# The last LayerNorm of a two-layer decoder trunk: part of the mean's sum on TensorE, another order of subtractions and variance, another split of the multiplications, and more, smaller stores

### Which function is being tuned?

```python
def _ln(x, g, b):
    xf = x.astype(jnp.float32)
    mu = jnp.mean(xf, -1, keepdims=True)
    var = jnp.mean(jnp.square(xf - mu), -1, keepdims=True)
    y = (xf - mu) * lax.rsqrt(var + LN_EPS) * g.astype(jnp.float32) + b.astype(jnp.float32)
    return y.astype(x.dtype)

def _layer(x, ...):                       # two such layers
    z = x @ w_in                          # 2048 -> 3584
    ...                                   # attention, gated convolution, pooling
    x = _ln(DEEPNORM_ALPHA * x + mix, ln1_g, ln1_b)
    up_ext = jnp.concatenate([ffn_prev, x @ w_up], 1)
    hc = _dwconv3(up_ext, ffn_conv_w)
    g, val = jnp.split(hc, 2, -1)
    f = (jax.nn.silu(g) * val) @ w_down   # 5632 -> 2048
    x = _ln(DEEPNORM_ALPHA * x + f, ln2_g, ln2_b)
```

### What was edited?

In the last group of the last LayerNorm the sum of chunks 12 to 15 is no longer made by GpSimd additions: four float32 products with the matrix of ones ("psum") add them in PSUM to the product that makes the mean. The variance is a step of its own ("var") in the generator of every LayerNorm of the kernel, instead of a part of "stats" on VectorE. The last group has a generator of its own, `ln_tail`: two subtractions ahead of the variance, four more behind it, ten of sixteen multiplications on GpSimd (before: eight), and the last block of four chunks stored in two halves.

```diff
+TAIL = 12
+TAIL_AHEAD = 6
+TAIL_GPSIMD = (0, 1, 3, 4, 6, 8, 9, 11, 12, 14)
...
-        step("stats", l=l, t=which, gi=gi, lo=lo, hi=hi, free=bank_free.get(BM[gi]))
-        side.append(ln_norm(l, which, gi, final))
+        tail = final and gi == 2
+        step("stats", l=l, t=which, gi=gi, lo=lo, hi=hi, free=None if tail else bank_free.get(BM[gi]), arg=tail)
+        side.append(ln_tail(l, which, gi) if tail else ln_norm(l, which, gi, final))
...
+        step("var", **kw)
         sub(0)
         affq = []
         for c in range(16):
...
             if final and c % 4 == 3 and c > 3:
-                step("store", arg=c // 4 - 1, **kw)
+                step("store", arg=(c - 7, c - 3), **kw)
...
         if final:
-            step("store", arg=3, **kw)
+            step("store", arg=(12, 16), **kw)
...
+    def ln_tail(l, which, gi):
+        lo, hi = GRP[l][gi]
+        kw = dict(l=l, t=which, gi=gi, lo=lo, hi=hi)
+        for c in range(2):
+            step("sub", j=c, **kw)
+        step("var", **kw)
+        for c in range(2, TAIL_AHEAD):
+            step("sub", j=c, **kw)
+        for c in range(18):
+            if c < 16:
+                step("mulg" if c in TAIL_GPSIMD else "mulv", j=c, **kw)
+                if c + TAIL_AHEAD < 16:
+                    step("sub", j=c + TAIL_AHEAD, **kw)
+            if c > 1:
+                step("aff", j=c - 2, arg=(c - 2 in TAIL_GPSIMD, True), **kw)
+            if c in (5, 9, 13):
+                step("store", arg=(c - 5, c - 1), **kw)
+            elif c > 14 and c % 2 == 1:
+                step("store", arg=(c - 3, c - 1), **kw)
+            yield
...
-                lag.append(add)
+                if not (final and gi == ng - 1 and m >= TAIL):
+                    lag.append(add)
...
             if final and gi == ng - 1:
+                for m in range(TAIL, 16):
+                    step("psum", l=l, t=which, j=m, gi=gi, lo=lo, hi=hi, free=bank_free.get(BM[gi]) if m == TAIL else None, arg=kind)
                 squares(3)
                 parts()
                 ln_stats(l, which, gi, lag, final)
...
+        elif s.kind == "psum":
+            if s.free is not None:
+                w.wait_ge(*s.free)
+            w.wait_ge(K.vev, "ones")
+            w.wait_ge(K.vev, (s.arg, l, s.j, s.gi))
+            e.matmul(PSB[BM[s.gi]][:, 0:n], lhsT=M.oned_f[:, :], rhs=core.xT(s.j, s.lo, s.hi), start=(s.j == TAIL), stop=False)
...
-            w.wait_ge(K.gln, ("s1", l, s.t, s.gi, 15))
+            w.wait_ge(K.gln, ("s1", l, s.t, s.gi, TAIL - 1 if s.arg else 15))
             e.matmul(PSB[BM[s.gi]][:, 0:n], lhsT=M.oned_f[:, :], rhs=core.sums(s.t, s.gi, n),
-                     start=True, stop=True).then_inc(*K.sums.did(("mean", l, s.t, s.gi)))
+                     start=not s.arg, stop=True).then_inc(*K.sums.did(("mean", l, s.t, s.gi)))
...
-        elif s.kind == "stats":
+        elif s.kind == "var":
```

More of the change, by code:

```diff
@@ L1862, in sync_program @@
         elif s.kind == "store":
-            q = s.arg
+            c0, c1 = s.arg
+            q = c0 // 4
             block, (lo, hi) = 4 * s.gi + q, core.out_columns(s.gi)
-            w.wait_ge(K.aln, ("aff", l, s.t, s.gi, 4 * q + 3))
-            e.dma_start(out=d.y[block, :, 0:4 * (hi - lo)], in_=core.out_block(s.gi, q)).then_inc(*K.oy[block % NOUT].did(block))
+            a0, a1 = (c0 - 4 * q) * (hi - lo), (c1 - 4 * q) * (hi - lo)
+            w.wait_ge(K.aln, ("aff", l, s.t, s.gi, c1 - 1))
+            e.dma_start(out=d.y[block, :, a0:a1], in_=core.out_block(s.gi, q)[:, a0:a1]).then_inc(*K.oy[block % NOUT].did(block))
     for block in range(12 - NOUT, 12):
```

### What did one profiled run look like?

The page is one execution under the profiler, slowest core; times in us unless marked ns, Lnnn a source line. Parts: engine busy times, 40 slices in busy tenths (PEclk is TensorE's granted clock), DMA queues, the critical chain, the costliest instruction groups (busy, mean ns, idle before and its releaser), DMA issues.

```text
span 2730.1 us, 52097 instructions; the slowest of 8 cores (2723.2 to 2730.1 us)
## 1 busy us (share of the span) xinstructions
PE 2650.9 (97%) x18188; PEld 1645.5 (60%) x18188; DVE 1748.1 (64%) x3616; ACT 972.4 (36%) x2069; POOL 789.7 (29%) x923
## 2 busy tenths in 40 slices
PE   6999999999999999999999999999999999999995
PEld 4655666665666566656565566566656656665663
DVE  0375457678667856875715754766775687668656
ACT  1575046440232033103646730655303311330236
POOL 2221055005201600340733011720250044015226
PEclk9999999999999999999999999999999999999998
DMA  9612823544443544353384245344354435434433
GB/s 145 128 32 57 205 45 69 102 79 76 88 75 64 93 78 70 64 97 66 70 230 63 48 140 122 63 78 70 75 98 73 74 63 98 78 60 80 88 56 130
DMA packets 80189, 238.17 MB, mean 87 GB/s; under 512 B 9484, under 2 KB 24468, under 8 KB 79380
## 3 DMA queue, kind: packets, MB, share of 16 engines
q0 software_dynamic: 61136, 190.24, 40.1%
q1 hardware_dynamic: 18788, 44.51, 4.8%
HBM read 406.07 MB, written 21.30 MB: 157 GB/s over the span
## 4 chain that ended last, share of the span: by engine, by line
PE 88%; DVE 3%; issue 3%; ACT 3%; POOL 1%; DMA 1%; DVEq 0%; POOLq 0%; ACTq 0%
PE ps L915 56%; PE ps L1013 14%; PE ps L972 6%; PE ps L951 4%; PE ps L960 3%; PE ps L930 1%; PE ps L1043 1%; DMA X<-xg 1%; PE ps L895 1%; POOL H L1754 1%; PE ps L1068 1%; PE ps L1028 1%; DVE scr L1544 1%; ACT X L1253 0%; PE ps L1074 0%
## 5 line engine op out<-in xcount | busy, mean ns | idle before, releaser
L915 PE MATMUL ps<-X,slab 128*128 128x386 bf16 (+3 forms) x10752 | 1648.6, 314 | 8.3 <-DVE scr L1547 3.7
L915 PEld LDWEIGHTS ps<-X,slab 128*128 128x128 bf16 x10752 | 1035.0, 97 | 604.2 <-issue 30.3
L1191 ACT ACTIVATE scr<-ps,fcw_s 128x384 f32<-128x384 f32 (+1 forms) x528 | 290.2, 554 | 906.7 <-PE ps L915 905.8
L1544 DVE SCALAR_TENSOR_TENSOR scr<-ps,fcw_s,scr 128x384 f32<-128x384 f32 (+1 forms) x528 | 307.9, 583 | 293.0 <-ACT scr L1191 292.9
L1511 DVE TENSOR_TENSOR xT<-xT,ps 128x928 f32<-128x928 f32 x288 | 315.4, 1118 | 63.8 <-PE ps L1013 52.7
L1547 DVE SCALAR_TENSOR_TENSOR scr<-ps,fcw_s,scr 128x384 f32<-128x384 f32 (+1 forms) x528 | 309.3, 586 | 56.0 <-DVE scr L1544 1.4
L1676 POOL DMA_DIRECT2D slab<-w_up x88 | 48.1, 546 | 715.5 <-PE ps L915 678.4
L1554 DVE TENSOR_TENSOR H<-scr 128x384 bf16<-128x384 f32 (+1 forms) x264 | 159.2, 603 | 92.8 <-ACT scr L1209 63.5
L972 PE MATMUL ps<-H,slab 128*128 128x136 bf16 (+2 forms) x1920 | 196.5, 259 | 0.2 <-DVE xT L1518 0.2
L972 PEld LDWEIGHTS ps<-H,slab 128*128 128x128 bf16 x1920 | 145.0, 98 | 52.7 <-issue 4.5
L1226 ACT ACTIVATE scr<-xT 128x384 bf16<-128x384 f32 (+1 forms) x192 | 94.4, 497 | 207.8 <-DVE xT L1431 83.9
(11 more groups left out here) (204 smaller groups left out, 2307.4 us busy)
## 6 DMA issues: line engine op xcount, KB each, us to landing
slab<-w_up POOLq DMA_DIRECT2D x176, 512.0 KB, 7.1
slab<-w_dn POOLq DMA_DIRECT2D x96, 384.0 KB, 5.7
slab<-w_in POOLq DMA_DIRECT2D x56, 512.0 KB, 9.7
slab<-w_o POOLq DMA_DIRECT2D x32, 512.0 KB, 8.3
xT<-xr SPq DMA_DIRECT2D x16, 532.0 KB, 13.6
xT<-spill SPq DMA_DIRECT2D x16, 532.0 KB, 13.1
slab<-w_dl POOLq DMA_DIRECT2D x16, 512.0 KB, 6.6
spill<-xT SPq DMA_DIRECT2D x2, 3072.0 KB, 18.9
```

What stands on the lines that cost most here:

```text
L915: mm = e.matmul(PSB[s.bank][:, 0:n], lhsT=core.weights(s.slab, k, s.mcol * 128, 128), rhs=core.X(k, s.lo, s.hi), start=(k == 0), stop=(k = ...
L1191: e.activation(out=M.scr[s.buf][:, 0:m], in_=PSB[s.bank][:, 0:m], func=AF.Copy, scale=core.fcw(l, PR0[s.b] + s.j + s.t * NPAIR, 0)).then_i ...
L1544: e.scalar_tensor_tensor(out=cvt[:, 0:m], in0=ps[:, 1:1 + m], scalar=core.fcw(l, tix, 1), in1=cvt[:, 0:m], op0=ALU.mult, op1=ALU.add).then ...
```

### How fast was the old version?

| what | value |
|---|---|
| time, median of 3 runs | 2730.99 us |
| the profiled execution's own time | 2731.72 us |
| span of its slowest core (core 6) | 2730.1 us |
| spans of all cores | 2723.2 to 2730.1 us |
| PE busy | 2650.9 us (97%) |
| DVE busy | 1748.1 us (64%) |
| ACT busy | 972.4 us (36%) |
| POOL busy | 789.7 us (29%) |
| granted TensorE clock, mean of the core | 0.991 |
| the last stores of 592 KB each, issue to landing | median 3.6 us |

### What was expected?

Nearly the whole span was taken to be bound by TensorE. The ending's terms were to sum to about 0 and later variances elsewhere to add 2 to 3 us, giving 2733 us, range 2726 to 2741.

### Faster or slower?

The edit hardly moved the run time (+0.47%).

The changed kernel takes 2744.43 us (median), the kernel before 2731.23 us in the same comparison: a ratio of 1.0047, 95% interval 1.0026 to 1.0069, so slower by about 13 us and clear of noise, though within 2%. In the profiled execution (2743.94 us) the cores end between 2734.5 and 2742.3 us; before, it was 2723.2 to 2730.1 us. In some executions one die has a lower clock for a part of the span or all of it; ratios leave out the runs that this makes clearly longer, and where a profile shows such a die (the second experiment, and the third in part) the cores read here are on the other one.

A forecast was written before the change was run, and what follows sets the result against it.

The forecast's parts named there:

- the last 30 us: End of the span, where TensorE is done: the change was said to act there, with a sum of about 0.
- TensorE's waits for squares: LayerNorms before the end: 0.5 to 1 us more at some four places, plus 2 to 3 us.
- ScalarE, in order: Outside the ending: ScalarE waits for each later variance with squares and evacuations behind it, part of the plus 2 to 3 us.
- The terms of the ending: Last LayerNorm group: mean 2.5 us earlier, variance 1.2 us later, gaps and store small gains; sum about 0.
- The four float32 products: Ending, ahead of the last sum of squares: estimated at 0.6 us each for 296 columns.
- the left-over work ahead of the variance: Ending, VectorE: the previous group's left-over work now comes before the variance and takes 4.2 us.
- the two subtractions: Ending, VectorE: two subtractions behind the left-over work and before the variance, 0.9 us.
- The mean: Ending: without the wait for GpSimd's additions it can be ready about 2.5 us earlier.
- ScalarE's 25 affine steps: Ending: almost gapless for 13.90 us and setting the end, so earlier subtractions and GpSimd products gain at most 0.5 us.
- Gaps and the halved store: Ending: at most 0.5 us from gaps in ScalarE's affine steps, some 0.7 us from halving the last store.
- The strongest way to the other side: VectorE never blocks on the variance, left-over work leaves the end, ScalarE starts 3 us earlier: 2727 us, faster within 2%.

The follow-up runs named there:

- the second experiment: The kernel before with only the variance moved, as a step behind the previous group's left-over chunks, and the old ending; ratio 1.0040.
- the third in part: The changed kernel with 24 additional products, results overwritten, ahead of the second sum of squares in each LayerNorm's last group; ratio 1.0068.

### Why was the prediction wrong?

The forecast was 2733 us with a range of 2726 to 2741; the kernel takes 2744.43 us. The direction was right, and the place of the loss was named, though as a side effect beside "the last 30 us", where the change was said to act; its term was sized at about a sixth of what it is.

The main cause is the line that makes the variance a step of the generator. It applies to every LayerNorm, not only the last. In the second group's statistics the generator of the first group is not yet through, so VectorE takes the variance 4.30 us behind the mean instead of 2.44 us (first LayerNorm, core 2, the slowest core). ScalarE's inverse root, the squares behind it and at last TensorE wait for it, and behind the longer wait TensorE's clock often falls to half. With that line alone added to the kernel before, the ratio was 1.0040 (1.0025 to 1.0054); with the variance put back and all the rest of the change kept, 0.9998 (0.9987 to 1.0008).

Point by point:

- TensorE's waits for squares were put at 0.5 to 1 us more at some four places, 2 to 3 us in all (the four places alone make 2 to 4). This is the step that failed. The four places are there, one in each LayerNorm, in the third group's tiles. But TensorE's wait for the squares grew from 1.67 to 3.52 us in the first, 1.85 us and not 0.5 to 1, and by 1.8 us in each of the others; on the odd cores it grew from at most 0.4 us to between 2.6 and 3.3. And the forecast priced only the wait. It left out what a longer wait does to the clock: on the slowest core the granted clock fell to 0.50 with it each time, and the 32 products behind it took 5.4 to 6.9 us where they take 4.20. Together the four places cost 14.8 us on that core (4.68, 3.50, 3.13 and 3.50), of which the waits are 7.3 us and the slower products 7.3 us. With products added in the wait, whose result nobody reads, the clock of that core stayed at 1.00 and the 32 products took 4.20 us each time.
- ScalarE, in order, was to wait for the variance with squares behind it. Right, but only part of it. ScalarE's wait at the logarithm rose from 0.76 to 2.60 us. By the Trainium skill, page "TensorE: Matmul & The Clock Gate", section "Architectural detail: the array is 16× 32×32, not 1× 128×128", ScalarE's and VectorE's queues are strict first in, first out, and this trace agrees: the squares stayed behind the logarithm. With the logarithm moved behind the variance in ScalarE's order as well, the ratio fell to 1.0025 (1.0014 to 1.0036), about half. By that run's trace the rest is carried by VectorE, which then stood 2.21 us before its first multiplication (1.09 us in the changed kernel) with an evacuation behind it; no run shows this part alone.
- The terms of the ending were to cancel to about 0. Right in the sum, 0.6 us on the slowest core from the last tile to the end and nothing measurable when the ending was run alone, though both sides were smaller than forecast. The four float32 products took 2.16 us together (2.4 forecast), the left-over work ahead of the variance 4.18 us (4.2 forecast), the two subtractions 0.74 us (0.9). The mean came 1.8 us earlier behind the last tile (2.5 forecast), the variance 0.8 us later (1.2 forecast).
- ScalarE's 25 affine steps were said to be full already, so that more multiplications on GpSimd feed nothing. Right: 13.89 us against 13.88 us on the same core before, although GpSimd was through with its ten multiplications 6.5 us ahead of ScalarE's last step. Gaps and the halved store were to give 1.2 us; from the first of these affine steps to the end of the span it was 0.2 us (20.77 and 20.54 us).
- The strongest way to the other side was that VectorE no longer blocks on the variance and ScalarE starts 3 us earlier at the end. VectorE's wait of 1.12 us before the variance did go. It was idle time on an engine that did not bound this stretch, and longer waits of ScalarE and TensorE came in its place. At the end ScalarE began its 25 affine steps 9.8 us behind the last tile, 0.9 us later than before.

What stays open: why the clock fell after some of these waits and not after others of the same length.

### What carries over to other kernels?

Where every engine walks one common list of steps, moving a step to the back on one engine moves the waits of every engine that is in order behind its result: look up who consumes it, and what stands behind that consumer. Leave a short result that others wait for ahead of bulk work, even if the engine idles a microsecond for it. And price a wait of TensorE twice, once for its length and once for the products behind it at half clock: here the second was up to 2.7 us behind 1.85 us.

### What did the runs show of the hardware?

- The clock's fall doesn't go by the length of the one wait alone. After a wait of 3.58 us the next 32 products still took 4.20 us (the variance moved alone, third LayerNorm, core 2); after one of 2.90 us, in the same place with the root moved as well, they took 5.39 us.
- Waits well under 3 us were enough at times: with the root moved as well, the 32 products of 370 columns behind a wait of 2.05 us took 6.87 us instead of 5.19 (last LayerNorm, core 1). At the same places of the kernel before, and of the one with the variance put back, the waits of 1.67 to 1.82 us on the even cores were never followed by slower products, in 32 stretches.
- One and the same program differs between cores in one execution: in the changed kernel even cores, with one program and the same shapes, ended 7.8 us apart (2734.5 and 2742.3 us), with mean granted clocks of 0.994 and 0.991. 4.5 us of it lie in the stretches of the first three LayerNorms (33.26, 32.00 and 31.84 us against 30.42, 31.65 and 30.48).
- Keeping TensorE at work with products whose result nobody reads did hold the clock at 1.00 (3.18 us of them, behind a wait of 1.10 us for their bank). They outlast the wait that they fill: a stretch took 31.12 us, more than the 30.42 us with that wait and no fall of the clock, less than the 33.26 us with the fall, and more than the 28.58 us with the shorter wait and no such products.
